# A table of 80 candidate places per head instead of 256, in the product-key search of an encoder block

**Profile.** One profiled execution on the slowest core, in us unless ns is written; L12 is line 12 of the kernel. 1 busy time (PEld: TensorE's weight loads), 2 busy tenths in 40 slices (PEclk: granted clock), 3 DMA queues, 4 the chain that ended last, 5 costly groups with the idle time before them and its releaser, 6 DMA issues.

```text
span 1905.5 us, 15361 instructions
## 1 busy us (share of the span) xinstructions
PE 1372.6 (72%) x4740; PEld 800.6 (42%) x4740; DVE 1384.5 (73%) x3015; ACT 373.6 (20%) x862; POOL 586.5 (31%) x525
## 2 busy tenths in 40 slices
PE   8988757997988854687767664887776665655554
PEld 7855643874655632243445322343454221111111
DVE  0324279768485699878677998777577989888887
ACT  0223111113351112344010111442011110000000
POOL 0000023333322221434323342534233344444441
PEclk9989878998999886798988776888988787777777
DMA  6431669998889966899999889989999899999996
GB/s 239 152 114 56 240 248 397 422 420 349 335 360 416 408 266 271 346 385 338 419 419 418 315 339 418 363 343 404 417 419 411 309 344 385 422 422 422 421 422 261
DMA packets 100226, 659.86 MB, mean 346 GB/s; under 512 B 10544, under 2 KB 11056, under 8 KB 23344
## 3 DMA queue, kind: packets, MB, share of 16 engines
q0 software_dynamic: 73728, 536.90, 69.6%
q1 hardware_dynamic: 26416, 121.98, 16.4%
HBM read 656.74 MB, written 2.10 MB: 346 GB/s over the span
## 4 chain that ended last, share of the span: by engine, by line
PE 38%; DVE 30%; DMA 23%; issue 5%; ACT 2%; POOL 1%; DVEq 0%; POOLq 0%; SPq 0%; ACTq 0%
DMA ring<-in_uv,idx_cur 20%; PE bank L1243 13%; DVE ring L827 11%; PE bank L1274 4%; PE bank L1073 4%; PE bank L1214 4%; DVE y_dve L847 3%; PE bank L1200 3%; PE bank L1082 2%; PE bank L1188 2%; PE bank L1171 2%; PE bank L1124 2%; DMA wbuf<-in_w_chunks 1%; DVE work L633 1%; POOL ring L529 1%
## 5 line engine op out<-in xcount | busy, mean ns | idle before, releaser
L529 POOL DMA_INDIRECT ring<-in_uv,idx_cur x512 | 582.4, 1138 | 1019.4 <-PE bank L1243 923.7
L827 DVE CUSTOM_DVE_ANT_0 ring<-ring,h_cur 128x1024 f32<-128x1024 f32 x512 | 610.8, 1222 | 152.7 <-DMA ring<-in_uv,idx_cur 147.9
L1243 PE MATMUL bank<-ring,proj 128*128 128x512 f32 x620 | 368.1, 747 | 210.2 <-DVE proj L844 120.2
L1243 PE MATMUL bank<-ring,diag 128*128 128x512 f32 x628 | 359.4, 724 | 205.6 <-DVE diag L844 138.9
L1243 PEld LDWEIGHTS bank<-ring,proj 128*128 128x128 f32 x620 | 139.2, 236 | 421.7 <-DVE proj L844 170.7
L1243 PEld LDWEIGHTS bank<-ring,diag 128*128 128x128 f32 x628 | 136.7, 228 | 406.4 <-DVE diag L844 186.1
L847 DVE SCALAR_TENSOR_TENSOR y_dve<-ring,wts,y_dve 128x1024 f32<-128x1024 f32 x200 | 255.9, 1279 | 1.9
L1016 ACT ACTIVATE gelu<-dots 128x2 f32<-128x2 f32 x256 | 51.7, 203 | 986.4 <-DVE dots L827 985.7
L647 DVE TENSOR_REDUCE negmax<-bank 128x1 f32<-128x512 f32 x64 | 42.6, 687 | 78.7 <-PE bank L1124 78.3
L517 POOL COPY idx_cur<-idx_new 128x64 int32<-128x64 int32 x8 | 3.7, 464 | 269.4 <-DVE idx_new L818 269.4
L1274 PE MATMUL bank<-wbuf,proj 128*128 128x256 f32 x384 | 84.3, 379 | 0.0
(11 more groups left out here) (150 smaller groups left out, 1384.6 us busy)
## 6 DMA issues: line engine op xcount, KB each, us to landing
wbuf<-in_w_chunks SPq DMA_DIRECT2D x36, 1024.0 KB, 10.7
proj<-in_w_chunks SPq DMA_DIRECT2D x28, 1024.0 KB, 13.6
ring<-in_w_in SPq DMA_DIRECT2D x17, 1024.0 KB, 5.0
wbuf<-in_w_in SPq DMA_DIRECT2D x12, 1024.0 KB, 9.3
ring<-in_uv,idx_cur POOLq DMA_INDIRECT x512, 12.0
wbuf<-in_b_gate SPq DMA_DIRECT2D x4, 1024.0 KB, 7.8
work<-in_w_chunks SPq DMA_DIRECT2D x16, 256.0 KB, 13.7
proj<-in_ln SPq DMA_DIRECT2D x4, 1024.0 KB, 10.4
```

What stands on the lines that cost most here:

```text
L529: nc.gpsimd.indirect_dma_start(out=slot(n), out_offset=None, in_=uv_d, in_offset=bass.IndirectOffsetOnAxis(ap=idx_cur[:, i:i + 1], axis=0) ...
L827: ins = v.tensor_tensor_reduce(out=u, in0=u, in1=h_cur[:], scale=1.0, scalar=0.0, op0=ALU.mult, op1=ALU.add, accum_out=dots[:, n % STAGED: ...
L1243: ins = t_.matmul(bank[j][:], diags[n % STAGED], slot(n)[:, D + j * 512:D + (j + 1) * 512], start=False, stop=False, skip_group_check=True)
```

**Timings so far.**

| | us |
|---|---|
| median of 3 runs | 1912.06 (1908.0 to 1916.73) |
| the profiled execution's own time | 1907.26 |
| its span in the trace | 1905.5 |
| VectorE (DVE) busy | 1384.5 (73%) |
| TensorE (PE) busy | 1372.6 (72%) |
| GpSimd (POOL) busy | 586.5 (31%) |
| ScalarE (ACT) busy | 373.6 (20%) |
| DMA, mean rate over the span | 346 GB/s, 659.86 MB |

**Computes.**

```python
q = (hf @ w_query).reshape(T, 8, 2, 128)
s = jnp.einsum('thid,hind->thin', q, sub_keys)             # (T, 8, 2, 128)
sv, si = lax.top_k(s, 16)                                  # best 16 of each side, sorted
cand = (sv[:, :, 0, :, None] + sv[:, :, 1, None, :]).reshape(T, 8, 256)
cv, ci = lax.top_k(cand, 16)
i1 = jnp.take_along_axis(si[:, :, 0, :], ci // 16, axis=-1)
i2 = jnp.take_along_axis(si[:, :, 1, :], ci % 16, axis=-1)
experts = i1 * 128 + i2
gates = jax.nn.softmax(cv, axis=-1)
# per token 128 experts: u, v = rows of two (16384, 1024) tables
a = jnp.einsum('td,thkd->thk', h, u)
w = gelu(a) * gates
y = jnp.einsum('thk,thkd->td', w, v)
```

**Change tried.** The sums of a head's two sorted lists are held in a table of 80 places: the best of the first list with all 16 of the second (places 0 to 15), the next seven with the first eight each (16 to 71), and the last eight with the first (72 to 79). The pair at rank a of the first list and b of the second has (a+1)(b+1)-1 pairs at least as good, so a pair outside this table is not among the best 16. The table is made by three additions instead of one. The searches (`top16`, unchanged) run over 80 places per head. The place found is turned into a and b by shifts, comparisons and additions: `tail` is the low three bits where the place is 72 or more, `wide` is 8 where it lies in 8 to 15. The offset of each table in `work` stays, and eq, the gathers and everything else are as before.

```diff
--- before.py
+++ after.py
@@ -47,6 +47,7 @@
 HI = 2 * HEADS
 SLOTS = HEADS * TOPK
 RING = 9
+CANDS = 16 + 7 * 8 + 8
 BATCH = 2
 STAGED = 4 * BATCH
 ALPHA = 2.0 ** 0.25
@@ -62,7 +63,7 @@
 W_BUFS = 4
 
 
-DVE_STEPS = 199
+DVE_STEPS = 211
 BEGIN_STEPS = 4
 FIN_STEPS = 8
 
@@ -225,7 +226,10 @@
         qqT = W(2, 2048).rearrange("p (t q) -> p t q", t=HI)
         s = W(0, 2048).rearrange("p (t n) -> p t n", t=HI)
 
-        cand = [W(2 + n).rearrange("p (h n) -> p h n", h=HEADS // 2) for n in range(2)]
+
+
+        cand = [work[:, (2 + n) * 1024:(2 + n) * 1024 + HEADS // 2 * CANDS].rearrange("p (h n) -> p h n", h=HEADS // 2)
+                for n in range(2)]
         eq = [W(n).rearrange("p (k a) -> p k a", a=TOPK) for n in range(2)]
 
         def small(n, i, width=SLOTS // 2):
@@ -759,10 +763,13 @@
                     n = int(name[-1])
                     steps.wait()
                     sv4 = sv[:].rearrange("p (h i) k -> p h i k", i=2)[:, 4 * n:4 * n + 4]
-                    steps.alone(v.tensor_tensor(
-                        cand[n].rearrange("p h (a b) -> p h a b", a=TOPK),
-                        sv4[:, :, 0, :].unsqueeze(3).to_broadcast([P, 4, TOPK, TOPK]),
-                        sv4[:, :, 1, :].unsqueeze(2).to_broadcast([P, 4, TOPK, TOPK]), ALU.add))
+                    va, vb = sv4[:, :, 0, :], sv4[:, :, 1, :]
+                    steps.did(v.tensor_tensor(cand[n][:, :, 0:16], va[:, :, 0:1].to_broadcast([P, 4, 16]), vb, ALU.add))
+                    steps.did(v.tensor_tensor(cand[n][:, :, 16:72].rearrange("p h (a b) -> p h a b", a=7),
+                                              va[:, :, 1:8].unsqueeze(3).to_broadcast([P, 4, 7, 8]),
+                                              vb[:, :, 0:8].unsqueeze(2).to_broadcast([P, 4, 7, 8]), ALU.add))
+                    steps.alone(v.tensor_tensor(cand[n][:, :, 72:80], va[:, :, 8:16],
+                                                vb[:, :, 0:1].to_broadcast([P, 4, 8]), ALU.add))
                 elif name.startswith("best"):
                     steps.pass_wait()
                     n = int(name[-1])
@@ -782,6 +789,7 @@
                 cols = slice(n * half, (n + 1) * half)
                 pa, pb = small(n, 0).bitcast(U32), small(n, 1).bitcast(U32)
                 paf, pbf, e1, e2 = [small(n, i) for i in (2, 3, 4, 5)]
+                tail, row, wide = [small(n, i) for i in (8, 9, 10)]
                 sif = small(n, 6, SLOTS).rearrange("p (h i k) -> p h i k", h=4, i=2)
                 if part == "A":
 
@@ -791,11 +799,17 @@
                                     ALU.subtract).then_inc(cv_shifted, 1)
 
                     cif = ci[:, hs, :].rearrange("p h k -> p (h k)")
-                    steps.did(v.tensor_scalar(pa, cif, 4, None, ALU.logical_shift_right))
-                    steps.did(v.tensor_scalar(pb, cif, TOPK - 1, None, ALU.bitwise_and))
+                    steps.did(v.tensor_scalar(pa, cif, 3, None, ALU.logical_shift_right))
+                    steps.did(v.tensor_scalar(pb, cif, 7, None, ALU.bitwise_and))
                     steps.alone(v.tensor_copy(sif, si[:, 8 * n:8 * n + 8, :].rearrange("p (h i) k -> p h i k", i=2)))
-                    steps.did(v.tensor_copy(paf, pa))
-                    steps.alone(v.tensor_copy(pbf, pb))
+
+
+                    steps.did(v.scalar_tensor_tensor(tail, cif, 72.0, pb, ALU.is_ge, ALU.mult))
+                    steps.did(v.tensor_scalar(row, pa, 1.0, 0.0, ALU.subtract, ALU.max))
+                    steps.alone(v.tensor_scalar(wide, pa, 1.0, 8.0, ALU.is_equal, ALU.mult))
+                    steps.did(v.tensor_tensor(pbf, pb, tail, ALU.subtract))
+                    steps.alone(v.tensor_tensor(paf, row, tail, ALU.add))
+                    steps.alone(v.tensor_tensor(pbf, pbf, wide, ALU.add))
                     return
 
                 pf, e, i = (paf, e1, 0) if part == "B" else (pbf, e2, 1)
```

**Forecast.** VectorE was taken to bound the selection stages of blocks 1 to 3. Block 0's first half, 3.3 us, plus blocks 1 to 3, 19.8, less 2 at the edges gave 21 us: from 1912 to 1891 us, range 1883 to 1901.

**Effect.** Faster: a run takes 0.98% less time than it did.

The changed kernel takes 1889.42 us (median of 4 runs, 1887.19 to 1892.73); the kernel before took 1910.03 us beside it (4 runs, 1905.95 to 1916.73). The medians lie 20.6 us apart. The ratio of the runs made side by side is 0.9902, with a 95% interval from 0.9881 to 0.9923, which is 18.7 us, between 14.7 and 22.7; so the change is worth about 1.0%. The profiled execution took 1891.61 us, with a span of 1889.4 us.

A forecast was written before the change was run, and what follows sets the result against it.

The forecast's parts named there:

- The main cause: Selection stages of blocks 1 to 3, bounded by VectorE: 20 searches per half block shortened from 256 to 80 elements.
- The size of the searches' saving: Each half block's 20 searches: about 1.05 ns an element, 176 fewer elements, 0.18 us each, 3.6 us saved.
- The table's sum and the decoding: Each half block: three short sums save 0.5 us, decoding of nine operations for five adds 0.8 us; net saving 3.3 us.
- The second half of block 0: It lies in a stretch where the DMA share is 0.99, so its shorter work gains nothing.
- The first half of block 0, 3.3 us, counted in full: It runs before any gather, so its whole saving of 3.3 us counts.
- Blocks 1 to 3, 19.8 us less 2 us where the gathers take over: Six halves in VectorE-bound stretches gain 19.8 us; 2 us are taken off at the edges, where gathers become the bound.
- The loss to the gathers: At the edges of the VectorE-bound stretches in blocks 1 to 3, gathers take over as the bound: 2 us taken off.
- argument from the mean rate: VectorE-bound stretches: 50 us at 336 GB/s would take 41 us at 407 GB/s; the change takes out at most some 7.
- The slower outcome, 1917 us: Shorter searches hidden behind gathers and TensorE, longer decoding costs 0.8 us in seven halves, ending at 1917 us; slower: chance 0.03.

**Why the prediction was right.**

The prediction was 1891 us, 21 us faster, within 1883 to 1901. The changed kernel took 1889.42 us, 20.6 us less than the 1910.03 us measured beside it, and 18.7 us less by the ratio (0.9902, interval 0.9881 to 0.9923).

The terms are these. The tokens are worked on in four blocks; VectorE selects the experts of a block in two halves of four heads each. In a half it fills a table of candidate sums, searches it for the best 16 of each head, and decodes the places found. Block 0 is selected before the expert rows are gathered by DMA; the selections of blocks 1 to 3 run beside the gathers and sums of the block before.

**The main cause: the searches for the best 16 of the table are shorter, in stages that VectorE bounds.** Per half block there are 20 of them, and each fell from 256 to 80 elements. With the full change, but the searches put back to 256 places by a filling with the lowest value, the kernel took 1915.8 us, 8.3 us more than the kernel before beside it (ratio 1.0041, 1.0027 to 1.0055). With the searches alone shortened, over the first 80 places of the old table and so with partly other experts, it took 1885.4 us, 22 us faster (ratio 0.9886, 0.9867 to 0.9905). The smaller table and the longer decoding nearly cancel. That VectorE bounds the stages of blocks 1 to 3 is seen in its waits: from a block's first candidate table to the clearing of y_dve, where the sums of the block before are done, it was busy 258.7 of 283.2 us before the change and never waited for a gather. It was busy 20.3 us less after the change, and the stretches were 21.6 us shorter.

**The size of the searches' saving: right.** The prediction took 0.18 us a search from the maximum's 279 ns at 128 elements and 413 ns at 256. The maximum over 80 elements takes 231 ns, 182 ns less. In block 0's first half the four heads' searches took 8.20 us before and 4.54 us after: 3.66 us less, for 3.6 predicted. The Trainium skill, "VectorE: DVE Perf Modes", section on the TRN2 errata, has a rule of the same form, a fixed part and a part by the elements, for a float32 addition of two tensors: (N + 151)/0.96 ns. The additions of this case agree with it, with 1225 ns at 1024 elements (the formula gives 1224) and 385 ns at 224 (391).

**The table's sum and the decoding: right.** Predicted were 0.5 us saved by three short additions in place of a long one, and 0.8 us added by nine small operations in place of five. In block 0's first half, where nothing else interferes, the additions up to the first search went from 1.40 to 0.81 us, and the decoding from 0.79 to 1.58 us. The whole way from the table to the indices fell from 18.9 to 15.4 us, 3.5 us for 3.3 predicted. Over eight halves VectorE's busy time fell by 26.3 us; 26 were predicted.

**The second half of block 0 brings nothing of its own: borne out.** The prediction gave it nothing, because DMA is full there. It took 3.3 us less too (32.6 us for 35.9). With the change in block 0 alone the kernel was 2.6 us faster (interval 0 to 5.5 us), which excludes the 6.6 us of both halves.

**The first half of block 0, 3.3 us, counted in full: not shown.** The prediction let it count whole, because it runs before any gather. The 3.5 us are there at the first gather, and in the two profiles they don't last. With the change in block 0 alone, and with the full change, block 1's first candidate table stands 420.5 and 420.4 us behind block 0's; in the kernel before, 420.6 us. With the full change the lead is still 2.3 us where block 1's gates are added up, and is gone at its first LayerNorm. Between the two lie sums and a projection that the chain puts on TensorE. Before (start, us, what):

```profile
569.61 7.11 PE bank L1243 x12
...
582.06 8.99 DMA wbuf<-in_w_chunks
591.05 0.04 issue
591.09 3.70 PE bank L1188 x8
```

and after:

```profile
569.36 8.36 PE bank L1257 x12
...
583.06 8.98 DMA wbuf<-in_w_chunks
592.03 0.04 issue
592.08 5.40 PE bank L1202 x8
```

The same twelve and eight matmuls take 1.25 and 1.70 us more. The granted clock (the third figure from the end) in four stretches of 10 us, before and after:

```profile
561.03:571.03 10.00, 7.10 (x30) 4.29 (x29) 6.44 (x13) 5.95 (x10) 4.82 (x4) 0.94 1.02 412
571.03:581.03 10.00, 9.26 (x26) 4.23 (x25) 8.07 (x16) 3.28 (x7) 6.02 (x4) 0.89 1.01 419
581.03:591.03 10.00, 7.87 (x19) 3.21 (x17) 4.87 (x8) 0.00 (x0) 0.13 (x1) 1.00 1.02 421
591.03:601.03 10.00, 9.20 (x30) 4.96 (x31) 6.16 (x11) 1.29 (x4) 3.10 (x3) 1.00 1.02 412
```

```profile
563.12:573.12 10.00, 7.10 (x28) 4.16 (x27) 7.21 (x13) 6.36 (x9) 3.39 (x3) 0.77 1.02 414
573.12:583.12 10.00, 9.26 (x26) 4.34 (x25) 7.13 (x15) 2.67 (x5) 4.88 (x4) 0.89 1.01 420
583.12:593.12 10.00, 7.81 (x18) 3.24 (x17) 3.85 (x5) 0.00 (x0) 0.00 (x0) 0.96 1.01 421
593.12:603.12 10.00, 9.26 (x26) 4.45 (x26) 5.57 (x9) 1.18 (x3) 2.81 (x2) 0.87 1.02 406
```

0.94, 0.89, 1.00, 1.00 of full speed before, 0.77, 0.89, 0.96, 0.87 after. The kernel with the change in block 0 alone shows the figures of after, the one with the change in blocks 1 to 3 alone those of before. So in these four profiles the lower clock and the lost lead come together. It is not lost always: the kernel with the short searches over the old table, which won 3.7 us in block 0's first half, shows 0.83, 1.00, 1.00 and 1.00 in the same four stretches, and block 1's first table stood 6.5 us nearer to block 0's than before.

```profile
561.23:571.23 10.00, 7.92 (x20) 3.78 (x20) 8.94 (x17) 4.42 (x8) 3.50 (x3) 0.83 1.02 419
571.23:581.23 10.00, 9.32 (x22) 4.29 (x23) 6.58 (x11) 2.28 (x5) 2.26 (x3) 1.00 1.01 419
581.23:591.23 10.00, 7.70 (x18) 3.15 (x17) 3.37 (x6) 0.00 (x0) 0.22 (x1) 1.00 1.01 412
591.23:601.23 10.00, 9.26 (x46) 7.74 (x45) 6.92 (x13) 2.66 (x5) 4.82 (x4) 1.00 1.03 420
```

With searches over 16 places, 4.3 us were won in the first half and 2.2 us were left at block 1's first table. That the earlier gathers bring the lower clock was not shown, and one profiled execution of each kernel does not tell how often the lead is lost. By the times, the full change (ratio 0.9902) and the change in blocks 1 to 3 alone (0.9900) can't be told apart, and what block 0 brings stays open between 0 and some 3 us.

**Blocks 1 to 3, 19.8 us less 2 us where the gathers take over: right, by the times and by the waits.** The change in blocks 1 to 3 alone made the kernel 18.5 us faster (ratio 0.9900, 0.9881 to 0.9920), where 17.8 us stood in the sum. With the full change the three selections themselves fell by 6.7, 6.4 and 5.2 us, 18.2 us of the 19.8. With the sums of the last gathers behind them they fell by 21.6 us in the profiled execution of the full change and by 17.2 us in that of blocks 1 to 3 alone. The difference lies mostly in VectorE's wait for TensorE's last sums, which the prediction had left out: 8.5 us in the three stretches before, 5.1 us with the full change, 8.3 us with blocks 1 to 3 alone. So the sum of 21 us came out with its largest term sound and its smallest one, block 0's, in doubt; without that term it would be 17.8 us, or 1894 us, which is within the range too. That the time fell within 2 us of the forecast is in part luck.

**The loss to the gathers is real, and it lies within the stages.** Before, VectorE never waited for a gather in these three stretches; with the full change it waited 1.1 us, with the change in blocks 1 to 3 alone 2.6 us, and with the short searches over the old table 4.3 us, for the 2 us taken off. With the full change it is this row, from 1455 to 1554 us:

```profile
DVE ring L841 <- DMA ring<-in_uv,idx_cur: 1.1, 1, 1.1
```

In block 3's last selection stage the chain of work that ended last, which before held only VectorE's own work and short waits for the GELU until the last sums, now runs through 7.56 us of a gather's landing. The DMA share of that stage rose from 0.92 to 0.96. The prediction's argument from the mean rate (DMA has room for some 9 us in 50) holds for the stage as a whole and hides single gathers that come late.

**The slower outcome, 1917 us, did not come.** It needed the shorter searches to be hidden behind gathers and TensorE while the longer decoding still cost its time. When the searches were made long again, the kernel lost all of its gain, so they were not hidden.

**What to carry to other kernels.**

Where one engine bounded a stage and the others had room, its saved time counted nearly one for one (18 of 20 us here), and it could be reckoned from two shapes of the same instruction, as a fixed part and a part by the element. Check how much room is left before going on. Searches over 16 places instead of 80 took another 8.0 us of work from VectorE in the selections of blocks 1 to 3, and these became only 3.7 us shorter, while VectorE's waits for gathers there rose from 1.1 to 4.8 us. A gain ahead of a long stretch that other engines bound is better tested by itself than added to the sum.

**What the runs showed of the hardware.**

The length of a search falls by the same slope down to very short rows: a maximum over 256, 128, 80 and 16 float32 elements a partition takes 413, 279, 231 and 164 ns, about 1.04 ns an element over about 147 ns. Searches with no wait between them overlap, so that four maxima over 80 elements took 0.67 us together, not 0.92.

Shortening the work ahead of a stretch by 3.5 us went with another pattern of TensorE's granted clock 310 us later (0.77 for 0.94 in one stretch of 10 us with the same 7.10 us of busy TensorE), the same in the two profiled kernels that had the table of 80 places in block 0, and those executions lost about what had been won. It need not be so: with 3.7 us won by short searches over the old table, the clock was at 1.00 in three of the four stretches and the lead grew to 6.5 us. What sets the pattern was not shown.
